# First stage and HGRN of a two-layer hybrid backbone as one stretch of lists

### What does this kernel compute?

```python
def adaln(cond, w_mod, b_mod):
    m = (silu(cond) @ w_mod + b_mod)[:, None, :]
    return jnp.split(m, 3, axis=-1)                      # shift, scale, gate
h = rmsnorm(x, norm_gain[0]) * (1 + scale) + shift       # for the context and the latent tokens
q, z_fwd, z_bwd, v, g = (h @ w_in_even)[...]             # HGRN2's columns, 4 heads of 128
f = lb + (1 - lb) * sigmoid(z);  k = (1 - lb) * sigmoid(-z)
# both directions: chunks of 32 tokens, cumulative log f, state 128x128 from chunk to chunk;
# each latent scan starts from the cached state
o = q_dec @ S_prev + lower(q_dec @ k_inv.T) @ v
o_a = rmsnorm(o, out_gain) * silu(g)
# then attention heads, output projection, and a second layer with an RG-LRU mixer
```

### What does the change do?

The barrier between `pre` and `hgrn` goes (`pre` joins `OPEN`), and `pre` shrinks to the modulation and the context tiles 16 to 19, of which tiles 14, 15, 12 and 13 are also normalised there. The other norms, transposes and modulations are pieces of HGRN's list. HGRN's weight blocks are loaded ahead of the modulation's end, and the tokens in the order in which HGRN reads them. Head 0 gets places of its own. The root and reciprocal become Ln and Exp on four tiles at once. The modulated write of the 16 latent tiles is all on DVE. The buffers of `pre` are laid into buffers of `hgrn`, `hT` and `yT` that are free at the time.

```diff
-    OPEN = {plan.index(("out", 0)), plan.index(("rg",))}
+    OPEN = {plan.index(("pre",)), plan.index(("out", 0)), plan.index(("rg",))}
...
+    FIRST = {
+        "Z": {(1, 0, 1, 0): 3400, (1, 0, 0, 0): 3650, (0, 1, 1, 1): 4580, (0, 1, 0, 1): 4670, (0, 1, 1, 0): 5450, (0, 1, 0, 0): 5500, (0, 0, 1, 1): 6630, (0, 0, 1, 0): 7320},
+        "V": {16: 4280, 17: 4380, 18: 4770, 19: 4820, 14: 5070, 15: 5160, 12: 6440, 13: 6490},
...
+    X_PLACE = {
+        "XS": {10: 4290, 11: 4300, 8: 4310, 9: 4320, 6: 5960, 7: 5970, 4: 5980, 5: 5990, 2: 6460, 3: 6470, 0: 6480, 1: 6490},
+        "XR": {2: 4330, 1: 6150, 0: 6500},
+        "XN": {10: 4590, 11: 4591, 8: 4592, 9: 4593, 6: 6340, 7: 6341, 4: 6342, 5: 6343, 2: 6900, 3: 6901, 0: 6902, 1: 6903},
+        "XT": {(3, 0): 3990, (3, 1): 4090, (2, 0): 4850, (2, 1): 5000, (1, 0): 6400, (1, 1): 6500, (0, 0): 7000, (0, 1): 7200},
+        "XV": {(3, 0): 4090, (3, 1): 4180, (2, 0): 4900, (2, 1): 5100, (1, 0): 6680, (1, 1): 6780, (0, 0): 7130, (0, 1): 7300},
+    }
...
+    X_ORDER = [16, 17, 18, 19, 14, 15, 12, 13, 10, 11, 8, 9, 6, 7, 4, 5, 2, 3, 0, 1]
+    X_BUFFER = {8: 0, 9: 1, 7: 2, 6: 3, 5: 0, 4: 1, 3: 4, 2: 5, 1: 0, 0: 1}
...
+            def XT(at):                                   # PE
+                g, a = at
+                have(...)
+                for i in range(4 * g, 4 * g + 4):
+                    q.wait_ge(*sg["xn"].at((0, i)))
+                for k in range(4 * a, 4 * a + 4):
+                    for i in range(4 * g, 4 * g + 4):
+                        ins = pe.transpose(out=x_turned(g, k)[:, ...], in_=x_xn(lays[0], i)[:, 128 * k:128 * (k + 1)], identity=ident_b)
...
+        def x_square(i):                                  # ACT
+            act.activation(out=L.junk, in_=x_tile(L, i), func=AF.Square, accum_out=L.stats[:, i:i + 1])
+        def x_root(g):
+            act.activation(out=four, in_=four, func=AF.Ln, scale=1.0 / 1024, bias=EPS)
+            act.activation(out=four, in_=four, func=AF.Exp, scale=-0.5)
...
+        def x_scale(i):                                   # DVE
+            ts(x_xn(L, i)..., x_tile(L, i), L.stats[:, i:i + 1], ALU.mult)
+            def XV(at):
+                for k in range(4 * a, 4 * a + 4):
+                    ins = ts(hT_all[:, k, 512 * g:512 * (g + 1)], x_turned(g, k), Amod[:, 0, 0, k:k + 1], ALU.mult, s2=fm[:, 0, k, 0:1], op1=ALU.add)
...
         def pre(p, L):                                    # POOL
-            q.wait_ge(*sg["fm"].at((0, 15)))
-            load_w(0)
-            load_w(1)
+            load_w(1)
+            (memsets of c and step, before at the start of hgrn)
+            q.wait_ge(*sg["wm_act"].at((0, 0)))
+            load_w(0)
...
+            weights(0)                                    # SP
+            load(8)
+            weights(1)
+            load(9)
+            state_in(0, lays[p + 1])
+            weights(2)
+            weights(3)
+            q.wait_ge(*sg["wm_dve"].at((0, 2)))
+            load(7)
+            q.wait_ge(*sg["wm_act"].at((0, 2)))
+            load(6)
+            q.wait_ge(*sg["xn"].at((p, 17)))
+            load(5)
+            q.wait_ge(*sg["xn"].at((p, 19)))
+            load(4)
+            q.wait_ge(*sg["mod_mm"].at((0, 11)))
+            load(3)
+            q.wait_ge(*sg["mod_mm"].at((0, 15)))
+            load(2)
+            q.wait_ge(*sg["xn"].at((p, 11)))
+            load(1)
+            q.wait_ge(*sg["xn"].at((p, 9)))
+            load(0)
```

More of the change, by code:

```diff
@@ L194, in lay @@
         if kind == "pre":
[L195 to L201, removed]
+            H = lay(("hgrn",))
+            hT_k = hT_f32.rearrange("p (k x) -> p k x", k=8)
+            yT_f32 = yT_all.rearrange("p k t -> p (k t)").bitcast(F32)
+            L.raw = [hT_k[:, 4 * half:4 * half + 4, 512 * c:512 * (c + 1)] for c in range(2) for half in range(2)]
+            L.wm = [r[:, 2048:4096].bitcast(BF16).rearrange("p (k n) -> p k n", k=8) for r in (H.qd_f32, H.kq_f32)]
+            L.silub, L.stats = H.silub, H.stats
+            pair = lambda v: v.rearrange("p (j a n) -> p j a n", j=2, a=2)
+            first_half = [L.raw[half].rearrange("p (j a) n -> p j a n", a=2) for half in range(2)]
+            L.xbuf = [pair(yT_f32[:, 1280:3328]), pair(H.Mb_f32)] + first_half + [pair(H.qd_f32[:, 2048:4096]), pair(H.kq_f32[:, 2048:4096])]
+            L.junk = yT_f32[:, 3328:3840].bitcast(BF16).rearrange("p (a n) -> p a n", a=2)
+            places = [(H.gs_f32, 0), (H.gs_f32, 512)] + [(H.late, 512 * n) for n in range(4)] + [(H.Mf_f32, 0), (H.Mf_f32, 512)]
+            L.xn = [v[:, c0:c0 + 512].bitcast(BF16) for v, c0 in places]
         if kind == "hgrn":
@@ L207, in lay @@
             L.step = [LA.f32(528) for _ in range(2)]
-            L.qd = [[LA.bf16(1024) for _ in range(2)] for _ in range(4)]
-            L.kq = [[LA.bf16(1024) for _ in range(2)] for _ in range(4)]
+            L.qd_f32, L.kq_f32 = LA.f32(4096), LA.f32(4096)
+            L.qd, L.kq = ([[v[:, 512 * (2 * s_ + d):512 * (2 * s_ + d + 1)].bitcast(BF16) for d in range(2)] for s_ in range(4)] for v in (L.qd_f32, L.kq_f32))
             L.kd = [LA.bf16(512).rearrange("p (i d) -> p i d", d=128) for _ in range(2)]
-            L.Mb = [LA.bf16(32 * 128).rearrange("p (n v) -> p n v", v=128), LA.bf16(8 * 128).rearrange("p (n v) -> p n v", v=128)]
-            L.Mf = LA.bf16(16 * 128).rearrange("p (n v) -> p n v", v=128)
+            L.Mb_f32, L.Mf_f32 = LA.f32(2048), LA.f32(1024)
+            L.Mb = [L.Mb_f32.bitcast(BF16).rearrange("p (n v) -> p n v", v=128), LA.bf16(8 * 128).rearrange("p (n v) -> p n v", v=128)]
+            L.Mf = L.Mf_f32.bitcast(BF16).rearrange("p (n v) -> p n v", v=128)
             L.N = [[LA.f32(128) for _ in range(9)] for _ in range(2)]
@@ L217, in lay @@
             L.attb = [LA.bf16(512).rearrange("p (d t m) -> p d t m", d=2, t=2) for _ in range(2)]
[L218 to L221, removed]
+            L.gs_f32 = LA.f32(5 * 256)
+            L.gs = [L.gs_f32[:, 256 * n:256 * (n + 1)].bitcast(BF16) for n in range(5)]
+            L.late = LA.f32(2048)
+            L.sq, L.t1, L.rs = L.late[:, 0:512], L.late[:, 512:1024], [L.late[:, 512 * n:512 * (n + 1)] for n in (2, 3)]
+            L.silub = LA.bf16(16).rearrange("p (k c) -> p k c", c=2)
+            L.stats = LA.f32(20)
             L.AB = [[LA.f32(64).rearrange("p (a n) -> p a n", a=2) for _ in range(2)] for _ in range(2)]
@@ L354, in build_once @@
     }
+    FIRST = {
[19 rows of a table added]
+    }
+    X_PLACE = {
[5 rows of a table added]
+    }
     def hgrn_steps():
-        placed = []
+        placed = [(at, (what, key)) for what, places in X_PLACE.items() for key, at in places.items()]
         for what, places in HG_PLACE.items():
             for key, at in places.items():
+                first = FIRST.get(what, {}).get(key, at)
                 if what in ("V", "VE"):
-                    placed.append((at, (what, key)))
+                    placed.append((first, (what, key)))
                     continue
@@ L368, in hgrn_steps @@
                         piece = (what, h)
+                        first = FIRST["I"][0]
                     else:
                         piece = (what, key[0], h, *key[1:])
-                    placed.append((at + h * HG_PERIOD, piece))
+                    placed.append((first if h == 0 else at + h * HG_PERIOD, piece))
         return [piece for at, piece in sorted(placed, key=lambda x: x[0])]
@@ L546, in rg_s, with x_tile, x_xn, x_banks @@
         return L.a[(2 * c + 2) % 3] if d == 0 else L.u[(c + 1) % 2][1]
[L550 to L559, removed]
+    PRE_W = [(0, cb) for cb in range(4)]
+    X_ORDER = [16, 17, 18, 19, 14, 15, 12, 13, 10, 11, 8, 9, 6, 7, 4, 5, 2, 3, 0, 1]
+    X_LOADS = [8, 9, 7, 6, 5, 4, 3, 2, 1, 0]
+    X_BUFFER = {8: 0, 9: 1, 7: 2, 6: 3, 5: 0, 4: 1, 3: 4, 2: 5, 1: 0, 0: 1}
+    X_SEM = ["xin0", "xin1", "xraw0", "xraw1", "xraw2", "xraw3"]
+    def x_tile(L, i):
+        return L.xbuf[X_BUFFER[i // 2]][:, i % 2]
+    def x_xn(L, i):
+        return L.xn[X_ORDER.index(i) % 8]
+    def x_banks(g, a):
+        return (3, 4) if (g, a) == (3, 1) else (5, 6)
+    def x_turned(g, k):
+        return banks[x_banks(g, k // 4)[k // 2 % 2]].bitcast(BF16)[:, 512 * (k % 2):512 * (k % 2 + 1)]
     def out_cond(i):
@@ L617, in W @@
                     ins.then_inc(*sg["mod_mm"].up((l, j)))
[L619 to L626, removed]
+            W(0, 0)
+            W(0, 1)
+            W(0, 2)
+            for i in range(16, 20):
+                q.wait_ge(*sg["xn"].at((p, i)))
+                for k in range(8):
+                    ins = pe.transpose(out=out_turned(k)[:, 128 * (i % 4):128 * (i % 4 + 1)], in_=x_xn(L, i)[:, 128 * k:128 * (k + 1)], identity=ident_b)
+                ins.then_inc(*sg["xnT"].up((p, i)))
+            W(0, 3)
         def hgrn(p, L):
@@ L638, in V @@
             def V(i):
+                have(i // 4)
                 wait_w(q, ("hv",))
@@ L645, in Z @@
             def Z(u, d, b):
```

(100 more changed lines are left out.)

22 lines of the change are left out of this document (11 added, 11 removed), and 17 rows, old and new, of the table FIRST.

### What did one profiled run look like?

One profiled execution on the slowest core, in us unless ns is written; L12 is line 12 of the kernel. 1 busy time (PEld: TensorE's weight loads), 2 busy tenths in 40 slices (PEclk: granted clock), 3 DMA queues, 4 the chain that ended last, 5 costly groups with the idle time before them and its releaser, 6 DMA issues.

```text
span 1337.9 us, 20277 instructions; the slowest of 8 cores (1315.9 to 1337.9 us)
## 1 busy us (share of the span) xinstructions
PE 929.6 (69%) x6481; PEld 445.9 (33%) x6481; DVE 905.1 (68%) x1401; ACT 861.2 (64%) x1254; POOL 127.1 (10%) x129
## 2 busy tenths in 40 slices
PE   1268968586785669888888769965775556750985
PEld 1233434243343324444444324432222222310332
DVE  2346668888788623455454457665999888988775
ACT  4577879698796815454656534458887888793322
POOL 0100001001000051012000100011012221010000
PEclk9999989789797789899999879988987778875898
DMA  9960031203003095868120948733022220008266
GB/s 293 223 127 5 11 30 14 31 1 39 6 7 35 4 135 55 100 93 96 45 33 1 204 123 243 227 124 31 5 20 20 20 20 4 1 1 267 95 206 234
DMA packets 111671, 108.15 MB, mean 81 GB/s; under 512 B 68880, under 2 KB 91600, under 8 KB 110800
## 3 DMA queue, kind: packets, MB, share of 16 engines
q0 software_dynamic: 79264, 29.89, 20.2%
q1 hardware_dynamic: 32304, 76.97, 18.1%
HBM read 108.39 MB, written 24.15 MB: 99 GB/s over the span
## 4 chain that ended last, share of the span: by engine, by line
PE 29%; DVE 26%; issue 17%; ACT 13%; DMA 12%; POOLq 1%; DVEq 1%; POOL 1%; SPq 0%; ACTq 0%
DVE phase L1272 10%; DVE phase L1264 8%; PE psum L774 8%; PE psum L870 5%; PE psum L593 5%; DVE phase L1275 4%; DMA y_all<-phase 3%; DMA phase<-w_mod 3%; PE psum L642 3%; ACT phase L1060 2%; DMA phase<-xall 2%; ACT phase L1230 1%; DVE persist L1264 1%; ACT persist L959 1%; ACT phase L1141 1%
## 5 line engine op out<-in xcount | busy, mean ns | idle before, releaser
L593 PE MATMUL psum<-persist 128*128 128x512 bf16 x1280 | 324.8, 407 | 123.0 <-ACT phase L1215 93.3
L1264 DVE TENSOR_TENSOR phase<-psum,phase 128x512 f32<-128x512 f32 (+4 forms) x228 | 154.2, 694 | 159.2 <-ACT phase L1143 64.7
L593 PEld LDWEIGHTS psum<-persist 128*128 128x128 bf16 x1280 | 128.8, 104 | 298.1 <-issue 180.3
L870 PE MATMUL psum<-phase,persist 128*128 128x512 bf16 x640 | 154.4, 397 | 26.3 <-DVE phase L1264 26.1
L774 PE MATMUL psum<-persist 128*128 128x512 bf16 x640 | 152.6, 387 | 27.5 <-POOLq L1856 9.9
L949 ACT ACTIVATE phase<-phase 128x1024 bf16<-128x1024 f32 x60 | 63.3, 1055 | 135.6 <-DVE phase L1264 126.9
L1272 DVE SCALAR_TENSOR_TENSOR phase<-phase,psum 128x128 f32<-128x128 f32 x304 | 105.1, 346 | 38.8 <-PE psum L678 7.9
L1272 DVE SCALAR_TENSOR_TENSOR phase<-psum,persist,phase 128x256 bf16<-128x256 f32 (+4 forms) x131 | 107.2, 862 | 12.7 <-ACT phase L1026 4.0
L1264 DVE TENSOR_TENSOR phase<-phase 128x2560 f32<-128x2560 f32 (+7 forms) x61 | 90.1, 1486 | 28.9 <-ACT phase L1230 25.7
L1272 DVE SCALAR_TENSOR_TENSOR phase<-phase 128x512 bf16<-128x512 f32 (+3 forms) x84 | 96.7, 1182 | 16.4 <-ACT phase L1207 11.6
L1125 ACT ACTIVATE phase<-phase 128x768 bf16<-128x768 f32 (+1 forms) x64 | 50.1, 789 | 78.6 <-DVE phase L1264 76.2
(11 more groups left out here) (143 smaller groups left out, 1383.7 us busy)
## 6 DMA issues: line engine op xcount, KB each, us to landing
phase<-xall SPq DMA_DIRECT2D x20, 1024.0 KB, 14.3
xres<-phase SPq DMA_DIRECT2D x10, 1024.0 KB, 8.2
phase<-xres SPq DMA_DIRECT2D x10, 1024.0 KB, 6.6
y_all<-phase SPq DMA_DIRECT2D x10, 1024.0 KB, 8.2
phase<-w_mod SPq DMA_DIRECT2D x8, 1024.0 KB, 17.1
persist<-w_in_e POOLq DMA_DIRECT2D x32, 256.0 KB, 9.7
persist<-w_mod POOLq DMA_DIRECT2D x11, 512.0 KB, 9.1
phase<-pm SPq DMA_DIRECT2D x4, 1280.0 KB, 7.8
```

The source lines that it names most:

```text
L593: ins = pe.matmul(out, lhsT=w[:, k, c0:c0 + n], rhs=rhs_of(k), start=k == 0, stop=k == 7)
L870: ins = pe.matmul(banks[2 * (i % 2) + half], lhsT=yT_all[:, k, 128 * i:128 * (i + 1)], rhs=L.woutg[c][:, k, 512 * half:512 * (half + 1)], ...
L1264: return dve.tensor_tensor(out=out, in0=in0, in1=in1, op=op)
```

### How fast was the old version?

| what | value |
|---|---|
| time, median of 3 runs | 1345.18 us (1342.33 to 1357.35) |
| the profiled execution | 1339.41 us, span of its slowest core 1337.9 us, granted clock 0.882 |
| busy share of the span | PE 69%, DVE 68%, ACT 64%, POOL 10% |
| chain that ended last | PE 29%, DVE 26%, issue 17%, ACT 13%, DMA 12% |
| HBM rate in the first four slices of 33.4 us | 293, 223, 127, 5 GB/s |
| DMA, whole span | 108.15 MB, mean 81 GB/s |

### What was expected?

The prediction took DMA as the bound up to 76 us and PE for head 0 from about 105 us. Gains of 25 us less 11 for turns less 2 for list order gave about 12: 1333 us, range 1316 to 1350.

### Faster or slower?

The kernel now needs 3.0% more time.

The changed kernel takes 1385.83 us (median of 4 runs) against 1344.81 us before: a ratio of 1.0295, 95% interval 1.0236 to 1.0354. It is slower by about 40 us. Some runs are slow, with the cores of one die at a lower granted clock than the others (one of these four, at 1440.52 us, and the profiled run of the kernel with one DVE piece moved, cores 0 to 3); medians include them, ratios and intervals do not. The profiled execution took 1375.81 us, with a span of 1374.3 us on the slowest core.

A forecast was written before the change was run, and what follows sets the result against it.

The forecast's parts named there:

- HGRN's first matmul near 65 us, 25 us earlier: Start of HGRN: 14 MB ahead at 3.6 us a MB, modulation near 61 us, first matmul near 65 instead of 89.83.
- The change moves no bytes away: DMA traffic of the whole kernel: the same bytes are moved, but HGRN can start once modulation is ready.
- 16 us of turns, of which 5 fall into idle gaps: PE in head 0: turns of 16 latent tiles at 1.01 us each, 5 us in idle gaps, 11 us paid.
- I expect their order in the lists to cost another 1 to 3 us rather than to set the pace: DVE and ACT in head 0: about 80% busy over 90 us, so list order costs only 1 to 3 us.
- The way to the other side: HGRN's recurrence held behind unlanded token work on DVE and ACT: 25 us given back plus 8, about 1353 us; slower 0.12.

### Why was the prediction wrong?

The prediction said 1333 us, 1316 to 1350, and gave slower by over 1% a chance of 0.12; measured were 1385.83 us, a ratio of 1.0295. In what follows "head 0" is the time from HGRN's first matmul to the issue of the next head's weights, a "place" is the number by which a piece of work is sorted into the lists of the engines, the "new places" are those that the diff gives to head 0's own pieces (`FIRST`), and times are medians over the eight cores unless a core is named.

**The main cause.** The order in which pieces stand in the in-order lists of PE, DVE and ACT made head 0 of HGRN take 129.5 us instead of 74.3: 55 us lost, more than twice the 23.6 us that the earlier start gave. It has two parts. First, head 0's own pieces got new places: with all token work put ahead of HGRN, head 0 took 91.2 us at the new places and 73.8 at the old ones, so they cost 17 us, and the kernel at the new places took 1.5% longer. Second, the token pieces inside head 0: 129.5 less 91.2 is 38 us, and with the same pieces put in a row ahead of HGRN its start comes 38.0 us later. As the kernel mixed them, the overlap bought nothing. 17 and 38 are the 55 us lost; 23.6 were gained; 31.6 remain at the end of head 0, as the median core's span grew by 31 us (1331.4 to 1362.4). The split is by subtraction: all token pieces inside head 0 with its own pieces at the old places was not run. The slowest core of the profiled runs and the medians of the timed runs differ by more, 36 and 40 us; where the rest goes was not followed.

**"HGRN's first matmul near 65 us, 25 us earlier": right in time, for a partly wrong reason.** It came at 65.5 us in the median of the cores. The sum had 4 MB of HGRN weights ahead of the modulation, but they are 1 MB for each of the two blocks (`hv` 1024 KB in one load, `hg 0` in four of 256 KB), and the text on the kernel before has their size wrong too. The other 2 MB are the tokens of tiles 12 to 15, issued from 39.8 us on, before the last `w_mod` block had landed. The median `w_mod` load landed in 20.8 us, 17.1 before. The Trainium skill's page "DMA: Bandwidth & Descriptors", section "Issuing engines are not separate DMA queues", says that transfers interleave on the same 16 DMA engines whoever started them; the longer landings agree with it.

**"The change moves no bytes away": right.** 108.15 MB in both profiles.

**"16 us of turns, of which 5 fall into idle gaps": too large, and the use of it wrong.** The 128 turns took 9.95 us of PE in head 0 (core 3), 0.62 us a tile; the prediction took 1.01 us from turns before the change, where all 20 tiles took 19.19 us (core 2), 0.96 a tile. That PE's busy time in head 0 rose by 16.1 us all the same is chance: the other 6.1 us are HGRN's own 373 matmuls, at a granted clock of 0.83 against 0.98. Nor were there 5 us of gaps: 3.5 of 74.7 us had been idle. And the prediction treated PE as the bound of head 0 all the way, because it was busy 20 of 20 us there before; PE was then idle for 43.0 us of 130.3.

**The step that failed: "I expect their order in the lists to cost another 1 to 3 us rather than to set the pace".** It rested on busy shares: about 80% for DVE and ACT over the 90 us that head 0 was expected to take. The work was summed about right, for DVE was busy 69.6 us and ACT 74.3 in head 0 (core 3), but in 130.3 us and not in 90: the order set the pace, and PE's idle time rose by 39.5 us where 1 to 3 had been allowed. The shares say only that the work fits. Each token group is a trip of its own through ACT, DVE, PE and DVE, and each HGRN unit is one through PE, ACT, DVE, ACT, DVE; in in-order lists a piece that waits holds back all that stands behind it, also what another engine waits for. The clearest case is one DVE piece that frees a PSUM bank, 1.65 us long, behind four token scales that waited for ACT's squares: PE stood for 11.6 us. Moving that piece ahead of the scales, with nothing else touched, ended head 0 6.2 us sooner (7.5 on cores 4 to 7) and took the ratio from 1.0295 to 1.0190.

**A step left out: head 0's own new places.** The diff had them in plain view, and the prediction gave them no term. They cost the 17 us above. In one wait of 7.30 us PE stood before a `V` matmul because the gate branch had taken a bank of the ring of three early and its SiLU stood late in ACT's list; the wait was the same with the norms and turns of the tokens moved to earlier places in head 0 and with no token piece in it, and absent at the old places. In the changed kernel as it stands this one wait does not show, so it is an instance of the 17 us and not of the changed kernel's own waits; what else the new places cost there was not followed wait by wait. The Trainium skill's page "Perfetto Trace Analysis", section "Optimization Strategy", says that bubbles that repeat on the engine that should be saturated can mean that there is not enough SBUF or PSUM for the next tile. Here the ring of three banks was long enough at the old places, with 3.5 us idle; what made it short was the order in which its banks came free.

**A second step left out: what the token work costs by itself.** Before the change it went on while tokens were still landing, the last of them at 76 us, and HGRN began at 89 us. Put ahead of HGRN, with the modulated writes all on DVE and one pair of banks as in the changed kernel, it ended at 103.3 us: DVE waited for PE before nearly every group of writes, 12.2 us in all on one core. With the halves on two pairs and the scales of a group made while PE turns the one before, the first matmul came at 97.3 us and the kernel was level with the one before (1.0022).

**The way to the other side** that the prediction named, the recurrence held behind token work on DVE and ACT, is of the right kind; its price was 33 us, and 55 were lost. It also said that token data had not landed, which is not so in the hole: from 60 to 195 us ACT waited once for tokens, 2.6 us, the DMA engines had next to nothing to do from 100 us on, and PE's two longest waits, 12.2 and 11.6 us, were for pieces of DVE.

**What stays open.** How much of the 38 us could be hidden by a better mix is not known: two mixes besides the changed kernel's were tried. With the norms of the last two groups moved ahead head 0 ended 1.3 us sooner than with the single move, and with half the tokens first and old places the 8 tiles inside cost 22.8 us where they cost 16.9 in a row. That no order gains is not shown.

### What carries over to other kernels?

Before two stages are merged into in-order lists, follow each piece that frees a buffer or a bank, and ask what stands in front of it on its engine and what that waits for; busy shares do not answer this. A merged stage needs three runs to be judged: the new work in a row ahead of the old order, the same with the new order, and the mix. The first tells what the new work costs, the second what the new order costs, and only the rest is the mix.

### What did the runs show of the hardware?

PE's granted clock was lower in the stretches with the waits, and the matmuls there took longer. In the changed kernel the granted clock was 0.66, 0.74 and 0.62 in the stretches 80 to 100, 120 to 140 and 140 to 160 us, where PE was busy 10.2, 6.7 and 9.7 of 20 us. After PE's wait of 4.27 us in the kernel with one DVE piece moved, eight matmuls of 128x512 took 3.57 us at a granted clock of 0.50 (446 ns each, the 1.2 GHz level); in head 0 before the change, sixteen took 3.45 us (216 ns each, the 2.4 GHz level). With all token work ahead of HGRN, the same 382 matmuls took 5 us longer at the new places than at the old, at a granted clock of 0.91 against 0.95; that all of the 5 us is the clock's was not shown. The Trainium skill's page "TensorE: Matmul & The Clock Gate", section "What's actually happening", calls the throttled state the default, from which activity releases the engine; the rows agree.
